# One seven-product pair in each of five feed-forward stages that also compute modulation vectors

### What does this kernel compute?

```python
def swiglu(h, w_gu, w_down):                       # first block
    gate, up = jnp.split(h @ w_gu, 2, axis=-1)     # h 256x1024, w_gu 1024x5632
    return (jax.nn.silu(gate) * up) @ w_down       # w_down 2816x1024
...
x = x + 0.5 * swiglu(rmsnorm(x, ffn1_norm[i]), ffn1_w_gu[i], ffn1_w_down[i])
...
# second block, per layer: the modulation vectors
m  = jnp.split((silu(c) @ mod_w[i] + mod_b[i])[:, None, :], 9, axis=-1)   # c: one vector of 1024
mc = jnp.split(silu(c_ctx) @ mod_w[i] + mod_b[i], 9, axis=-1)
```

### What was edited?

Five stages (ffn1_1, ffn2_1, ffn1_2, ffn2_2, ffn1_3) get one pair each, steps 5 and 6. The pair's weight blocks use the region of memory in which the pieces of `mod_w` used to land. Those pieces now come in halves (128x1024) to the buffer of normed tokens, one dot product per job, and the results of the multiplication that nobody reads go to the half itself or to `row`. A plan (`mod_plan`) deals the jobs out to the units of a stage: none to the pair, few to the unit before it. The low parts of the factor sums are made in two halves, the second one inside the first pair.

```diff
--- before.py
+++ after.py
@@ -57,7 +57,8 @@
 ROWS_AT = 1
 MOD_AT, FINAL_AT, AHEAD_AT, GATE_AT = 4, 4, 7, STEPS - 1
 
-PAIRS = {n: (2, 5, 8) for n in ("ffn2_3", "b0_ctx", "b0_ffn0", "b0_ffn1", "b1_ffn0", "b1_ffn1")}
+PAIRS = {n: (5,) for n in ("ffn1_1", "ffn2_1", "ffn1_2", "ffn2_2", "ffn1_3")}
+PAIRS |= {n: (2, 5, 8) for n in ("ffn2_3", "b0_ctx", "b0_ffn0", "b0_ffn1", "b1_ffn0", "b1_ffn1")}
 
 
 def units(name):
@@ -124,13 +125,22 @@
     return sum(MOD_SHARE[n] for n in MOD_OPS[:MOD_OPS.index(name)])
 CTX_CHUNKS = 5 * KC
 
-MOD_JOBS = [(m, w) for m in range(MOD_PIECES) for w in range(2 if 2 * m < CTX_CHUNKS else 1)]
+MOD_JOBS = [(k, w) for k in range(2 * MOD_PIECES) for w in range(2 if k < CTX_CHUNKS else 1)]
 
 
 def mod_jobs(name):
 
     a = mod_start(name)
-    return [g for g, (m, _) in enumerate(MOD_JOBS) if a <= m < a + MOD_SHARE[name]]
+    return [g for g, (k, _) in enumerate(MOD_JOBS) if a <= k // 2 < a + MOD_SHARE[name]]
+
+
+def mod_plan(name):
+
+    plan, jobs = units(name), mod_jobs(name) if name in MOD_OPS else []
+    pair = [kind == "pair" for kind, _ in plan] + [False]
+    room = [0 if k == 0 or pair[k] else 2 if pair[k + 1] else 4 if k == 1 else 8 if pair[k - 1] and k + 1 < len(plan) else 6 for k in range(len(plan))]
+    ends = [len(jobs) * sum(room[:k + 1]) // sum(room) for k in range(len(plan))]
+    return [jobs[a:b] for a, b in zip([0] + ends, ends)]
 ARENA = 15104
 LOADS = 2
 UPDATES = ("ffn", "gdn", "sb", "dsa", "attn", "conv", "final")
@@ -471,7 +481,7 @@
         f_q, f_k, f_v = area(5120, 4, T), area(6144, 4, NB), area(8192, 4, NB)
         a_p, a_p1, a_pt, a_tmp = area(10240, 3, NB), area(11776, 2, NB), area(12800, 2, NB), area(13824, NB)
         f_sq, f_rr = area(5120, 4 * T), area(6144, 4 * T)
-        m_raw, m_prod = area(3072, 2, PW), area(3072 + 2 * PW, 2, PW)
+        m_raw, m_prod = h_tok, row
         m_rows = c
         n_bias = g_v
 
@@ -935,7 +945,7 @@
 
                     n, f = at(block, s), FACTOR[block]
                     pe.wait_ge(lo_ready, n + 1)
-                    pe.wait_ge(x_lo_ready, before(i, "paired") + 1)
+                    pe.wait_ge(x_lo_ready, 2 * before(i, "paired") + 1 + f // 2)
                     for q in range(4):
                         w = slice(q * NB, (q + 1) * NB)
                         m = products(o, x_hi[:, f, q, :], x_lo[:, f, q, :], w_hi[:, n % SLOTS, w], w_lo[:, n % SLOTS, w], first and q == 0, q == 3)
@@ -1854,6 +1864,7 @@
                 def part(block, s, to):
 
                     act.wait_ge(w_used, at(block, s) + 1)
+                    act.wait_ge(x_lo_ready, 2 * before(i, "paired") + 1 + (to is part_c))
                     fn(to, wrk[:, use[name, f"A{s}"] % BANKS, :], ACT.Copy).then_inc(part_out, 1)
 
                 def pair(s, owed):
@@ -2368,7 +2379,7 @@
             act.wait_ge(loaded, 16 * LOADS)
             fn(small[:, 0:2 * KC], col("c", 0, 2 * KC), ACT.Exp, scale=-1.0).then_inc(silu_e, 1)
             for i, (kind, name, prm) in enumerate(ops):
-                if kind in ("gdn", "sb", "dsa") and mods_before(i):
+                if kind in ("gdn", "sb", "dsa", "ffn") and mods_before(i):
                     act.wait_ge(mod_sums, mods_before(i))
                 if i == 1:
                     act.wait_ge(const_loaded, 16)
@@ -2446,14 +2457,16 @@
 
             def modulation(g):
 
-                m, w = MOD_JOBS[g]
-                l = 2 * m // (9 * KC)
-                dve.wait_ge(mod_landed[m % 2], 16 * (m // 2 + 1))
-                if g:
+                k, w = MOD_JOBS[g]
+                l = k // (9 * KC)
+                dve.wait_ge(mod_landed[k % 2], 16 * (k // 2 + 1))
+                v, last = m_raw[:, k % 2, :], g + 1 == len(MOD_JOBS) or MOD_JOBS[g + 1][0] != k
+                if not last and g > 1:
+                    dve.wait_ge(mod_sums, g - 1)
+                elif last and w:
                     dve.wait_ge(mod_sums, g)
-                for b in range(2):
-                    j = 2 * m + b - l * 9 * KC
-                    ins = stt(m_prod[:, b, 0:D], m_raw[:, m % 2, b * D:(b + 1) * D], 1.0, m_rows[:, w, :], ALU.mult, ALU.mult, accum_out=der[:, l, w, j:j + 1])
+                j = k - l * 9 * KC
+                ins = stt(v if last else m_prod[:], v, 1.0, m_rows[:, w, :], ALU.mult, ALU.mult, accum_out=der[:, l, w, j:j + 1])
                 ins.then_inc(mod_sums, 1)
 
             def ffn(i, name, prm):
@@ -2503,14 +2516,14 @@
                     mine = jobs[share(s - 1):share(s)]
                     split_to(ns + 3 * s + 1)
                     hid_low(s - 1)
-                    for g in mine[:1]:
+                    for g in mine[:2]:
                         modulation(g)
                     split_to(ns + 3 * s + 2)
                     gated(s, 0)
                     gated(s, 1)
                     if s < STEPS - 1:
                         split_to(ns + 3 * s + 3)
-                    for g in mine[1:]:
+                    for g in mine[2:]:
                         modulation(g)
                 hid_low(STEPS - 1)
                 split_to(ns + 3 * STEPS)
@@ -2550,10 +2563,11 @@
                     steps.link(tt(x_sums[:, 2], a11, a21, ALU.subtract))
                     tt(x_sums[:, 3], x_sums[:, 1], a12, ALU.add).then_inc(x_summed, 1)
 
-                def factors_low():
-
+                def factors_low(part):
+
+                    f = slice(2 * part, 2 * part + 2)
                     dve.wait_ge(x_hi_ready, before(i, "paired") + 1)
-                    tt(x_lo[:], x_sums, x_hi[:].bitcast(F32), ALU.subtract).then_inc(x_lo_ready, 1)
+                    tt(x_lo[:, f], x_sums[:, f], x_hi[:, f].bitcast(F32), ALU.subtract).then_inc(x_lo_ready, 1)
 
                 def add_blocks(which, s):
 
@@ -2598,10 +2612,12 @@
                     split_to(n + 3)
                     for q in owed:
                         hid_low(q)
+                    if s == PAIRS[name][0]:
+                        factors_low(1)
                     split_to(n + 4)
                     dve.wait_ge(w_used, at("B21", s) + 1)
                     dve.wait_ge(part_out, 3 * g + 1)
-                    dve.wait_ge(x_lo_ready, before(i, "paired") + 1)
+                    dve.wait_ge(x_lo_ready, 2 * before(i, "paired") + 2)
                     if s != PAIRS[name][0]:
                         dve.wait_ge(pair_done, g)
                     tt(part_d, bank_of("B"), part_a, ALU.add).then_inc(gate_first, 1)
@@ -2621,6 +2637,7 @@
 
                 if scaled:
                     dve.wait_ge(rstd_ready, 2 * before(i, "norm") + 2)
+                jobs = mod_plan(name)
                 factors()
                 gated(0, 0)
                 gated(0, 1)
@@ -2635,7 +2652,7 @@
                     ahead = plan[k + 1][1] if k + 1 < len(plan) and plan[k + 1][0] == "pair" else None
                     split_to(at("d", owed[0]))
                     if k == 1:
-                        factors_low()
+                        factors_low(0)
                     if name in AHEAD and s == AHEAD_AT:
                         j = op_at(AHEAD[name])
                         normalise(j, src=(c,) if ops[j][0] == "attn" else None)
@@ -2643,6 +2660,9 @@
                         hid_low(q)
                     if ahead is not None:
                         add_blocks("T1", ahead)
+                    mine = jobs[k]
+                    for g in mine[:len(mine) // 2]:
+                        modulation(g)
                     if name == "b0_ctx" and s == FINAL_AT:
                         j = op_at("final_norm")
                         final(j, *ops[j][1:])
@@ -2652,6 +2672,8 @@
                     gated(s, 0)
                     gated(s, 1)
                     split_to(at("d", owed[-1]) + 1)
+                    for g in mine[len(mine) // 2:]:
+                        modulation(g)
                     if ahead is not None:
                         if ahead == PAIRS[name][0]:
                             split_to(at("d", owed[-1]) + 2)
@@ -3388,25 +3410,42 @@
                         nc.gpsimd.tensor_tensor(g_lts[:, lv % 2], g_lt, cst("levels", (lv + 1) * P, (lv + 2) * P).unsqueeze(1).to_broadcast([P, 8, P]),
                                                 ALU.mult).then_inc(stage("gdn_lts"), 1)
 
+            def block_sum(i, s, which):
+
+                g = starts[i]["pairs"] + PAIRS[ops[i][1]].index(s)
+                if which == "T3":
+                    pool.wait_ge(block_landed[HOME["B22"]], 16 * (g + 1))
+                    pool.wait_ge(sum_ready, 2 * g + 1)
+                else:
+                    pool.wait_ge(lo_ready, ring_at[i, ("B21", s)] + 1)
+                    pool.wait_ge(sum_ready, 2 * g + 2)
+                pool.dma_start(blocks[HOME[which]], blocks[HOME[ADDED[which]]], accum_op=ALU.add).then_inc(added[which], 16)
+
             def modulation(i, name):
 
-                start = mod_start(name)
                 if name in ROWS_IN:
                     pool.wait_ge(taken, use[name, "mrow3"] + 1)
```

(56 more changed lines are left out.)

### What does the profiler show before the change?

How to read it: one execution, slowest core, us unless ns; L and a number is a source line. 1 busy time by engine, 2 the same in 40 slices (tenths; PEclk the granted TensorE clock), 3 DMA queues, 4 the chain that set the end, 5 groups by cost and what they waited for, 6 DMA issues and landing times. The chain is left out here.

```text
span 3551.6 us, 45223 instructions
## 1 busy us (share of the span) xinstructions
PE 3455.2 (97%) x18348; PEld 2926.2 (82%) x18348; DVE 2462.3 (69%) x2743; ACT 1846.4 (52%) x2151; POOL 146.2 (4%) x152
## 2 busy tenths in 40 slices
PE   9999999999999999999999999999999999999999
PEld 7889888888888888888889878787888678788877
DVE  5776656666666678566677668787866567786586
ACT  5454444544645445545454456666664455655464
POOL 0001100000000000000001100000001000000000
PEclk9999999999999999999999999999999999999999
DMA  6642156664467763576752157575744147574574
GB/s 264 240 155 84 60 194 234 224 237 166 158 257 261 260 237 121 202 280 249 272 189 100 71 178 255 201 249 200 250 148 166 67 154 247 194 251 141 189 233 161
DMA packets 95741, 692.40 MB, mean 195 GB/s; under 512 B 10672, under 2 KB 10800, under 8 KB 12208
## 3 DMA queue, kind: packets, MB, share of 16 engines
q1 hardware_dynamic: 79344, 574.15, 43.0%
q0 software_dynamic: 16192, 115.35, 11.5%
HBM read 650.66 MB, written 1.05 MB: 183 GB/s over the span
## 5 line engine op out<-in xcount | busy, mean ns | idle before, releaser
L2391 DVE TENSOR_TENSOR w_lo<-raw,w_hi 128x2048 fp32r<-128x2048 f32 x468 | 1067.7, 2289 | 330.5 <-ACT w_hi L1662 330.3
L1662 ACT ACTIVATE w_hi<-raw 128x2048 fp32r<-128x2048 f32 (+1 forms) x470 | 895.4, 1909 | 372.0 <-PE acc L702 259.3
L700 PE MATMUL wrk<-w_hi,h_hi 128*128 128x512 f32 (+1 forms) x2040 | 795.4, 390 | 14.2 <-issue 5.4
L702 PE MATMUL wrk<-w_hi,h_lo 128*128 128x512 f32 (+1 forms) x2040 | 783.6, 384 | 0.0
L701 PE MATMUL wrk<-w_lo,h_hi 128*128 128x512 f32 (+1 forms) x2040 | 782.4, 384 | 0.0
L700 PEld LDWEIGHTS wrk<-w_hi,h_hi 128*128 128x128 f32 x2040 | 383.6, 188 | 95.1 <-issue 15.9
L700 PE MATMUL acc<-w_hi,hid_hi 128*128 128x512 f32 (+1 forms) x1160 | 454.4, 392 | 4.2 <-DVE hid_lo L2493 3.7
L702 PE MATMUL acc<-w_hi,hid_lo 128*128 128x512 f32 (+1 forms) x1160 | 450.9, 389 | 0.0
L701 PE MATMUL acc<-w_lo,hid_hi 128*128 128x512 f32 (+1 forms) x1160 | 450.6, 388 | 0.0
L702 PEld LDWEIGHTS wrk<-w_hi,h_lo 128*128 128x128 f32 x2040 | 383.3, 188 | 76.7
L701 PEld LDWEIGHTS wrk<-w_lo,h_hi 128*128 128x128 f32 x2040 | 383.9, 188 | 71.1 <-issue 0.2
(11 more groups left out here) (326 smaller groups left out, 4973.4 us busy)
## 6 DMA issues: line engine op xcount, KB each, us to landing
raw<-in_wts SPq DMA_DIRECT2D x469, 1024.0 KB, 4.9
arena<-in_mods POOLq DMA_DIRECT2D x72, 1024.0 KB, 5.1
arena<-in_wts SPq DMA_DIRECT2D x72, 1024.0 KB, 7.7
arena<-arena POOLq DMA_DIRECT2D x36, 1024.0 KB, 7.1
const<-in_const SPq DMA_DIRECT2D x1, 2112.0 KB, 17.4
c<-in_bias POOLq DMA_DIRECT2D x8, 256.0 KB, 3.0
x<-in_x SPq DMA_DIRECT2D x2, 512.0 KB, 6.9
c<-in_c SPq DMA_DIRECT2D x1, 1024.0 KB, 4.8
```

The source lines that it names most:

```text
L700: nc.tensor.matmul(o, l_h, r_h, start=first, stop=False, skip_group_check=True)
L702: return nc.tensor.matmul(o, l_l, r_h, start=False, stop=last, skip_group_check=True)
L1662: return nc.scalar.activation(o, i, f, **kw)
L2391: tt(w_lo[:, ns % SLOTS, :], v, w_hi[:, ns % SLOTS, :].bitcast(F32), ALU.subtract).then_inc(lo_ready, 1)
```

### What were the times without the change?

| | |
|---|---|
| time, median of 3 runs | 3556.15 us (3552.24 to 3557.05) |
| profiled execution | 3553.38 us, its span 3551.6 us |
| TensorE (PE) busy | 3455.2 us, 97% |
| weight loads (PEld) busy | 2926.2 us, 82% |
| VectorE (DVE) busy | 2462.3 us, 69% |
| ScalarE (ACT) busy | 1846.4 us, 52% |
| GpSimd (POOL) busy | 146.2 us, 4% |
| mean granted TensorE clock | 0.995 |

### What was expected?

TensorE was taken to bound the kernel. Per stage 2.1 + 1.7 + 1.2 + 0.9 = 5.9 us lost against 2.6 us saved, about 3.3 us; five lose 16 us, taken as 13 us: 3569 us, range 3556 to 3578 us.

### What happened to the run time?

Run time went up by 1.5%.

The kernel after takes 3607.13 us (median of 3 runs, 3604.77 to 3610.53) against 3556.15 us: 51.0 us more, a ratio of 1.0154 with a 95% interval of 1.0139 to 1.0168. The profiled execution took 3607.13 us, its span is 3605.3 us.

The account below looks back on a forecast made before the run.

Parts of the forecast that it names:

- The saving: Gate and up matmuls of a pair: 84 instead of 96, twelve at 0.22 us, 2.6 us per stage, 13 us in five.
- The gap at the first T2 product: TensorE waits before its first product of T2: 2.10 us as in ffn2_3, plus 1.2 us for one modulation job.
- The lower clock behind that gap: Behind the T2 gap: granted clock 0.68 for 5.3 us, as in ffn2_3, costing 1.7 us per stage.
- The opening: Stage's start: factor sums delay the first gated products by 0.90 us, as in ffn2_3.
- What the forecast called hidden: Modulation jobs on VectorE: same time; only waits for half-size transfers may show, behind the pair, where VectorE has room.
- The lower clock as one event per stage: Each changed stage: lower clock counted only behind the T2 gap, 1.7 us.
- The rival in the forecast: Modulation stages: T2's chain gets ahead, neither gap nor lower clock, all 13 us saved, 3543 us; faster by over 0.2%: 0.11.

### Why the forecast had the right side and a quarter of the size

The main cause: the change puts a pair into stages in which VectorE also forms the modulation vectors, and in a fixed order on that engine. TensorE lost 42.7 us of idle time in the five stages (45.5 against 2.8 us) while it saved only 13.6 us of work, and the lower clock behind the longer gaps took 15.8 us more. The sum is 42.7 + 15.8 - 13.6 = 44.9 us of the 51.6 us by which these stages grew in the traces; 6.7 us, some of them at the edges of the gaps, are not assigned. With all modulation work of the five stages left out, the kernel with its pairs was 16.4 us above the kernel before; with the pairs and their code left out and the modulation work kept in its new form, it was equal (ratio 0.9999, 0.9989 to 1.0008). So of the 51.0 us the pairs alone make 16.4 us, the modulation work alone nothing, and the two together another 34.6 us. Leaving out the pairs also puts the stages back on the code for stages without pairs, with another order of VectorE's work; no run kept the one without the other.

Point by point, as forecast (3569 us, 3556 to 3578) and as measured (3607.13 us):

- **The saving.** Forecast 2.6 us per stage, twelve matmuls. Right: the five stages have 60 matmuls fewer, and two starts are 0.227 us apart, 2.7 us per stage.
- **The gap at the first T2 product.** (VectorE adds two weight blocks to T2, ScalarE takes its high part, VectorE its low part, and only then TensorE can go on.) Forecast 3.3 us, 2.1 us as in an existing pair stage and 1.2 us for a modulation job in the chain. Measured 3.0 us in each of the five stages. With no job there it was 2.10 us, with T2 made first as well it vanished and 1.26 us stood before B21, the weight block whose product comes before that of T2. This term was right, in cause and nearly in size: the job costs 0.9 us there, not 1.2 us. In none of the five stages was it hidden.
- **The lower clock behind that gap.** Forecast 1.7 us per stage. In the kernel after, the granted clock of the 7 us behind the gap was 0.76 (ffn1_1), 0.77 (ffn2_1), 0.56 (ffn1_2), 0.76 (ffn2_2) and 1.00 (ffn1_3), so 1.7, 1.6, 3.1, 1.7 and 0 us were lost, 8.1 us instead of 8.5 us. Right in sum, though not in every stage; ffn1_2 and ffn1_3:

```profile
1247.50:1254.50 7.00, 7.00 (x18) 5.57 (x19) 6.68 (x5) 3.64 (x4) 0.00 (x0) 0.56 0.80 225
1770.60:1777.60 7.00, 7.00 (x30) 5.56 (x31) 7.00 (x6) 4.81 (x5) 0.00 (x0) 1.00 0.81 228
```

- **The opening.** Forecast 0.9 us. Measured 0.91 to 0.94 us in every one of the five, so nothing of it was hidden. The forecast had taken its sum of 16 us down to 13 us since this delay and the job might be hidden in part; that was wrong too, but small.
- **What the forecast called hidden.** This is the step that failed. It said that the modulation jobs cost VectorE the same time as before and that only their waits might show, behind the pair, where VectorE has room. The time is the same, but the places aren't. Two gaps were missing from the sum, 7.8 us ahead of the pair and 14.5 us more than before at the end of the stage, and with them 7.8 us of lower clock behind them: 30.1 of the 38 us by which the forecast was off. Of the 14.5 us at the end 4.1 us stood there without any modulation work too (6.9 against 2.8 us); the forecast put that at nothing as well.

The larger one is at the end of the stage. The timeline of the kernel after in ffn1_2, with the waits in brackets:

```profile
1337.96 3.70 ACT L1672 ACTIVATE w_hi<-raw 128x2048 fp32r<-128x2048 f32 x2
...
1339.89 2.29 DVE L2402 TENSOR_TENSOR w_lo<-raw,w_hi 128x2048 fp32r<-128x2048 f32 x1 [1.31 <-ACT w_hi L1672]
...
1341.56 0.58 ACT L1672 ACTIVATE hid_hi<-wrk 128x512 fp32r<-128x512 f32 x1
1342.10 1.22 DVE L2469 SCALAR_TENSOR_TENSOR h<-h,c 128x1024 f32<-128x1024 f32 x1
...
1343.25 1.22 DVE L2469 SCALAR_TENSOR_TENSOR h<-h,c 128x1024 f32<-128x1024 f32 x1
...
1344.39 0.68 DVE L2605 TENSOR_TENSOR hid_lo<-wrk,hid_hi 128x512 fp32r<-128x512 f32 x1
```

TensorE has turned the last hidden values by 1339.4 us and needs their two parts, high (hid_hi) and low (hid_lo). ScalarE first makes two high parts of weights, and VectorE first makes a low part of weights and two dot products. In the code for stages without pairs ScalarE had only one high part of weights ahead of hid_hi, VectorE's split stood before the gated products, and two dot products in the same place went with 0.93 us of waiting (kernel before, ffn1_2):

```profile
1310.72 2.29 DVE L2391 TENSOR_TENSOR w_lo<-raw,w_hi 128x2048 fp32r<-128x2048 f32 x1
...
1314.85 1.23 DVE L2456 SCALAR_TENSOR_TENSOR arena<-arena,c 128x1024 f32<-128x1024 f32 x1
...
1316.00 0.69 DVE L2493 TENSOR_TENSOR hid_lo<-wrk,hid_hi 128x512 fp32r<-128x512 f32 x1
```

Now it is 4.5 to 4.7 us in the three stages that a mixer follows, and 1.8 us in the two others, where TensorE has other work in between. With the two dot products cut to 8 columns the wait fell to 2.4 to 2.6 us and to 0, and the kernel was 37.6 instead of 51.0 us above the kernel before. With both moved behind hid_lo in full size, in a kernel with T2 made first and no job ahead of the pair, the time above the kernel before fell from 23.5 to 11.9 us. The 2.3 us that stay even without any modulation belong to the order of the splits in the pair code, by the timelines; no run changed that order.

The smaller one comes at the start of step 4, the last step before the pair: 1.5 to 2.7 us in four of the five stages. Step 3 ends with two jobs whose halves arrive late (timeline of ffn1_2 after):

```profile
1219.92 1.23 DVE L2469 SCALAR_TENSOR_TENSOR h<-h,c 128x1024 f32<-128x1024 f32 x1 [0.92 <-DMA h<-in_mods]
...
1223.68 1.23 DVE L2469 SCALAR_TENSOR_TENSOR h<-h,c 128x1024 f32<-128x1024 f32 x1 [2.52 <-DMA h<-in_mods]
```

VectorE stands in front of a dot product that nobody needs soon, and the low part of weights behind it comes 1.49 us too late for TensorE. The stage's block loads for the pair, 4 transfers of 1 MB, were issued 2.4 us before the first of these halves, and the DMA share of the 11 us around them is 1.02; at the same place of the stage in the kernel before (1191 to 1202 us) it was 0.73:

```profile
1209.00:1220.00 11.00, 11.00 (x50) 9.12 (x49) 6.23 (x9) 5.20 (x6) 1.06 (x2) 1.00 1.02 423
```

That the loads make the halves late is a reading of these rows; no run moved the loads.

With the jobs dealt out anew (in these four stages four instead of three in step 2, three instead of four in step 3, none instead of one in step 4) the four waits were gone. That deal alone, which also takes the job out of the gap before T2, gave 14.0 us back (51.0 to 37.0 us above the kernel before). A half is no quicker to arrive than a whole piece: 5.9 us for 512 KB after, 5.1 us for 1024 KB before. The Trainium skill (DMA: Bandwidth & Descriptors, section "Anatomy of one DMA") gives a transfer issued by GpSimd a fixed part of about 2.0 us beside a part that grows with the bytes. This trace agrees in that a half keeps more than half of a whole piece's time. By the same two parts a half would still land sooner than a whole piece, and here it didn't: it took 5.9 against 5.1 us, and 5.2 us with the five pairs left out.

- **The lower clock as one event per stage.** Forecast as a single 1.7 us, behind the T2 gap. In the kernel after, other gaps brought it back too: by the granted clock of the 7 us behind each, the ends of ffn1_1, ffn1_2 and ffn1_3 lost 6.2 us (0.76, 0.76 and 0.60) and the gap at the start of step 4 in ffn1_3 1.6 us (0.77). With the 8.1 us behind the T2 gaps this makes 15.9 us instead of the 8.5 us of the sum.

- **The rival in the forecast** (neither gap nor lower clock, 3543 us) didn't come about; the T2 chain stood in every one of the five stages.

The size, +13 us against +51 us, was wrong since the sum was read from a stage that already had pairs, and such a stage has no modulation jobs. Even the best order tried, T2 made first, no job before the pair and the last jobs behind hid_lo, remained 11.9 us above the kernel before (ratio 1.0035, 1.0020 to 1.0049): the opening, the wait before B21 and the end together leave TensorE idle for 21.5 us in five stages (4.6 + 6.3 + 10.6), more than the 13.6 us that five single pairs save.

### What carries over to other kernels?

A saving of 2.7 us of matmul time per stage is worth less than one exposed link of a chain between engines, so count the gaps that the new order makes before the matmuls that it takes away. Low-priority work on a helper engine is only free at the places where nothing needed soon stands behind it: two dot products of 1.2 us ahead of the last low part cost 13 us in five stages, and moving them behind it gave 11.6 us back (each is a difference of two medians, known to about 7 us). When the price of a feature is read from stages that already have it, look for what the new stages do besides; the interaction was 34.6 us of 51.0 us, while the new modulation path alone cost nothing that shows.

### What did the runs show of the hardware?

The lower clock doesn't follow a gap of a given length each time. In ffn2_3 the gap before the first T2 product is 2.10 us in both kernels. In the kernel before, the granted clock of the next 5.3 us was 0.68, so part of them ran at 1.2 GHz; in the kernel after it was 1.00, 2.4 GHz throughout:

```profile
2166.30:2171.60 5.30, 5.26 (x22) 4.15 (x23) 5.30 (x4) 4.38 (x4) 0.00 (x0) 1.00 0.85 206
```

With the modulation work left out the same gap is 2.10 us in all five changed stages, and the granted clock of the 4 us behind it was 1.00 in ffn1_1 and ffn1_2 and 0.57 to 0.68 in the other three. In the kernel after, the gaps of 1.49 to 2.00 us at the start of step 4 had 1.00 behind them (7 us), the one of 2.70 us 0.77.

In the trace with T2 made first and no job ahead of the pair, the granted clock behind the 1.26 us gaps before B21 was 1.00 in all five stages (4 us each), and the clock's share of the loss was 5.8 instead of 16.4 us, beside 16.6 us less idle time (gaps of 15.1 us before T2 and 7.8 us before step 4 gone, 6.3 us before B21 come). These are single executions, and the clock's share differs from one to the next. The two distances themselves are 0.43 us at the lower level and 0.227 us at the full one. The Trainium skill (TensorE: Matmul & The Clock Gate, section "Wait — 56ns, not 53.3ns?") states 426.7 ns between starts of 512-column matmuls at 1.2 GHz, with which the 0.43 us agree.

"Issue" in the profile didn't mean TensorE's own doing. The gap of 2.1 to 3.0 us under that name moved with VectorE's order and with one dot product, and it vanished when T2 was made earlier.
